# Squares for the RMS sums: added in f32 by VectorE for the MLP's output and for part of x, instead of one TensorE matmul per chunk

### What does this kernel compute?

```python
def rmsnorm(x, g):
    xf = x.astype(jnp.float32)
    y = xf * lax.rsqrt(jnp.mean(xf * xf, axis=-1, keepdims=True) + RMS_EPS)
    return (y * g.astype(jnp.float32)).astype(x.dtype)

def hybrid_layer(x, c, ...):
    h = rmsnorm(x, g_mix_pre) * (1.0 + scale_m[:, None]) + shift_m[:, None]
    ...                                    # attention, pooling and convolution of h, merged
    y = merged @ w_out
    x = x + gate_m[:, None] * rmsnorm(y, g_mix_post)
    h2 = rmsnorm(x, g_ff_pre) * (1.0 + scale_f[:, None]) + shift_f[:, None]
    y2 = jnp.square(jax.nn.relu(h2 @ w_ff1)) @ w_ff2
    return x + gate_f[:, None] * rmsnorm(y2, g_ff_post)
```

### What was edited?

For the MLP's output (all tiles) and for x in "f1" of tiles 2 and 3 and in "p1" of tiles 0 and 1 of the second layer, ScalarE writes the squares of chunks 0 to 6 in f32; VectorE adds them, chunk by chunk, and the last of its six adds writes bf16. TensorE then does two ones-matmuls for the tile: of that sum, and of the bf16 square of chunk 7. The adds of x are placed one unit after the squares, those of the MLP's output in the unit of the chunk. ScalarE writes x's squares into two f32 slots and waits for the add of two chunks earlier. A few entries of the tables move by up to six units. The semaphores' declarations are left out.

```diff
@@ -180,18 +180,18 @@
 U_F2 = (102, 182)
 U_QKV = (198, 210)
 U_END = 222
-RES_AT = {("mix", 0): (11, 1), ("mix", 1): (19, 1), ("mix", 2): (41, .75), ("mix", 3): (52, .75),
-          ("ff", 0): (119, .75), ("ff", 1): (130, .75), ("ff", 2): (199, 1), ("ff", 3): (207, 1)}
-SQY_AT = {("mix", 0): (0, 1), ("mix", 1): (8, 1), ("mix", 2): (30, 1), ("mix", 3): (38, 1)}
+RES_AT = {("mix", 0): (11, 1), ("mix", 1): (19, 1), ("mix", 2): (41, .75), ("mix", 3): (52, 0.75),
+          ("ff", 0): (119, .75), ("ff", 1): (130, .75), ("ff", 2): (198, 1), ("ff", 3): (207, 1)}
+SQY_AT = {("mix", 0): (0, 1), ("mix", 1): (8, 1), ("mix", 2): (24, 1), ("mix", 3): (38, 1)}
 SQX_AT = {("f1", 0): (12, 1), ("f1", 1): (21, 1), ("f1", 2): (42, .75), ("f1", 3): (54, .75),
-          ("p1", 0): (120, .75), ("p1", 1): (133, .75), ("p1", 2): (200, 1), ("p1", 3): (211, 1)}
-STAT_AT = {("f1", 0): 20, ("f1", 1): 29, ("f1", 2): 53, ("f1", 3): 65,
-           ("p1", 0): 131, ("p1", 1): 144, ("p1", 2): 209, ("p1", 3): 219}
-RSTD_AT = {("mix", 0): 10, ("mix", 1): 18, ("mix", 2): 40, ("mix", 3): 48,
+          ("p1", 0): (120, .75), ("p1", 1): (131, 0.75), ("p1", 2): (200, 1), ("p1", 3): (211, 1)}
+STAT_AT = {("f1", 0): 20, ("f1", 1): 29, ("f1", 2): 56, ("f1", 3): 65,
+           ("p1", 0): 132, ("p1", 1): 145, ("p1", 2): 209, ("p1", 3): 219}
+RSTD_AT = {("mix", 0): 9, ("mix", 1): 18, ("mix", 2): 38, ("mix", 3): 48,
            ("f1", 0): 21, ("f1", 1): 30, ("f1", 2): 54, ("f1", 3): 66,
            ("f4", 0): 118, ("f4", 1): 121, ("f4", 2): 198, ("f4", 3): 200,
-           ("p1", 0): 132, ("p1", 1): 145, ("p1", 2): 210, ("p1", 3): 220}
-MULT_AT = {("f1", 0): (27, 2), ("f1", 1): (31, 2), ("f1", 2): (62, 1.25), ("f1", 3): (68, 1.25),
+           ("p1", 0): 132, ("p1", 1): 145, ("p1", 2): 210, ("p1", 3): 221}
+MULT_AT = {("f1", 0): (27, 2), ("f1", 1): (31, 2), ("f1", 2): (63, 1.25), ("f1", 3): (68, 1.25),
            ("p1", 0): (140, 1.25), ("p1", 1): (146, 1.25), ("p1", 2): (215, 2), ("p1", 3): (221, 8)}
 MODU_AT = {("f1", 0): (28, 2), ("f1", 1): (32, 2), ("f1", 2): (63, 1.25), ("f1", 3): (69, 1.25),
            ("p1", 0): (141, 1.25), ("p1", 1): (147, 1.25), ("p1", 2): (216, 2)}
...
@@ -236,7 +236,8 @@
         v = u - 1 - U_F2[hf]
         if 0 <= v < 15:
             k, tl = ff2_order(l, hf)[v]
-            return "f4", hf * 2 + tl, k
+            return ("f4", hf * 2 + tl, {KD - 2: 0, KD - 1: KD - 1}[k]) if k >= KD - 2 else None
         if u == (U_F1[1] + 1, U_QKV[0])[hf]:
             return "f4", hf * 2 + 1, 7
     return None
...
@@ -369,6 +370,18 @@
             return relus[2] if hf == 0 and i < LATE_RELU and i % 2 else relus[i % 2]
+        sqf = (relus[0], relus[1])
+        sum_bf, last_sq = sqx[:, 0:2, :], sqx[:, 2:4, :]
+        sum_x = sqx[:, 0:2, :].rearrange("p n t -> p (n t)").bitcast(F32)
+        sqx_f = [sqx[:, 2 + 2 * i:4 + 2 * i, :].rearrange("p n t -> p (n t)").bitcast(F32) for i in range(2)]
+        def x_added(nl, what, t):
+            return t >= 2 if what == "f1" else t < 2 and nl > 0
         def aT(kc, tl):
             at = (16 + 2 * kc, 2 * (kc - 16), 2 * kc)[0 if kc < 16 else 1 if kc < 24 else 2]
             return view(M, (at + tl) * K1, K1, BF16)
...
@@ -479,6 +495,11 @@
                 e.wait_ge(merged_ready.sem, merged_ready[l, KD - 1, NT - 1])
             else:
                 e.wait_ge(x_ready.sem, x_ready[l, "mix", 1, KD - 1])
+        def square_slot(l, t, k):
+            added = [at for at in ff2_order(l, t // 2) if 0 < at[0] < KD - 1]
+            return added.index((k, t % 2)) % 2
         def tables(l):
...
@@ -516,15 +537,29 @@
             def x_stats(nl, what, t):
                 out, full = open_bank(("st", nl, what, t), 6 if what == "p1" else 7)
-                for k in range(KD):
-                    e.wait_ge(sqx_ready.sem, sqx_ready[nl, what, t, k])
-                    mm = e.matmul(out[:], lhsT=ones_bf[:], rhs=sqx[:, k, :], start=k == 0, stop=k == KD - 1)
+                first = KD - 2 if x_added(nl, what, t) else 0
+                for k in range(first, KD):
+                    if first and k == first:
+                        e.wait_ge(sum_x_ready.sem, sum_x_ready[nl, what, t, k])
+                    else:
+                        e.wait_ge(sqx_ready.sem, sqx_ready[nl, what, t, k])
+                    mm = e.matmul(out[:], lhsT=ones_bf[:], rhs=sqx[:, k, :], start=k == first, stop=k == KD - 1)
                 mm.then_inc(full, 1)
             def y_stats(l, what, t, k):
                 b = 6 + t % 2 if what == "f4" else (5, 6, 6, 7)[t]
                 if k == 0:
                     open_bank(("st", l, what, t), b)
+                if what == "f4" and k == 0:
+                    e.wait_ge(sum_ready.sem, sum_ready[l, t, KD - 2])
+                    e.matmul(ps[b][:], lhsT=ones_bf[:], rhs=sum_bf[:, t % 2, :], start=True, stop=False)
+                    return
+                if what == "f4":
+                    e.wait_ge(sqf_ready.sem, sqf_ready[l, t, k])
+                    e.matmul(ps[b][:], lhsT=ones_bf[:], rhs=last_sq[:, t % 2, :], start=False, stop=True).then_inc(
+                        banks.full[b], 1)
+                    return
                 e.wait_ge(sqy_ready.sem, sqy_ready[l, what, t, k])
                 n = sqy_ready.at.get((l, what, t, k), 1) - 1
                 mm = e.matmul(ps[b][:], lhsT=ones_bf[:], rhs=sqy[:, n % 3, :], start=k == 0, stop=k == KD - 1)
...
@@ -785,16 +820,27 @@
                     if last_x_stats[0]:
                         e.wait_ge(*banks.filled(last_x_stats[0]))
                     last_x_stats[0] = ("st", nl, what, t)
+                    if what == "p1" and nl > 0 and t % 2 == 0:
+                        e.wait_ge(*banks.filled(("st", nl - 1, "f4", t + 1)))
                 if what == "f1":
                     e.wait_ge(x_ready.sem, x_ready[nl, "mix", t, k])
                 elif nl > 0:
                     e.wait_ge(x_ready.sem, x_ready[nl - 1, "ff", t, k])
                 elif k % 4 == 0:
                     e.wait_ge(x_start[t][k // 4].sem, x_start[t][k // 4][0])
-                e.activation(out=sqx[:, k, :], in_=src[:, k, :], func=AF.Square).then_inc(
+                dst = sqx[:, k, :]
+                if x_added(nl, what, t) and k < KD - 1:
+                    dst = sqx_f[k % 2] if k > 0 else sum_x
+                    if k >= 3:
+                        e.wait_ge(sum_x_ready.sem, sum_x_ready[nl, what, t, k - 2])
+                e.activation(out=dst, in_=src[:, k, :], func=AF.Square).then_inc(
                     sqx_ready.sem, sqx_ready.mark((nl, what, t, k)))
             def square_y(l, what, t, k):
+                if what == "f4":
+                    square_to_sum(l, t, k)
+                    return
                 n = sqy_ready.n
                 if n >= 3:
                     old = squared_y[n - 3]
...
@@ -807,6 +853,27 @@
                 e.wait_ge(*banks.released(key))
                 e.activation(out=sqy[:, n % 3, :], in_=y_of(what, t, k), func=AF.Square).then_inc(
                     sqy_ready.sem, sqy_ready.mark((l, what, t, k)))
+            summed = []
+            def square_to_sum(l, t, k):
+                if k == 0:
+                    e.wait_ge(h_ready.sem, h_ready[l, "f1", 3, KD - 1] if t < 2 or l == DEPTH - 1 else
+                              h_ready[l + 1, "p1", 1, KD - 1])
+                    dst = xr[:, t % 2, :]
+                elif k == KD - 1:
+                    e.wait_ge(*banks.filled(("st", l, "f1", 3) if t < 2 or l == DEPTH - 1 else ("st", l + 1, "p1", 1)))
+                    dst = last_sq[:, t % 2, :]
+                else:
+                    dst = sqf[square_slot(l, t, k)]
+                    if len(summed) >= 2:
+                        e.wait_ge(sum_ready.sem, sum_ready[summed[-2]])
+                    summed.append((l, t, k))
+                e.wait_ge(*banks.released(("y2", l, t // 2, k, t % 2)))
+                e.activation(out=dst, in_=y_of("f4", t, k), func=AF.Square).then_inc(
+                    sqf_ready.sem, sqf_ready.mark((l, t, k)))
             def reciprocal_root(nl, what, t):
...
@@ -1390,8 +1457,32 @@
                 e.tensor_tensor(out=aT(kc, tl), in0=relu_of(hf, i), in1=relu_of(hf, i), op=ALU.mult).then_inc(
                     a_ready.sem, a_ready.mark((l, hf, i)))
+            def sum_squares(l, t, k):
+                if k == 0 or k == KD - 1:
+                    return
+                acc = xr[:, t % 2, :]
+                e.wait_ge(sqf_ready.sem, sqf_ready[l, t, k])
+                if k > 1:
+                    e.wait_ge(sum_ready.sem, sum_ready[l, t, k - 1])
+                if k == KD - 2:
+                    e.wait_ge(*banks.filled(("st", l, "f1", 3) if t < 2 or l == DEPTH - 1 else ("st", l + 1, "p1", 1)))
+                slot = square_slot(l, t, k)
+                e.tensor_tensor(out=sum_bf[:, t % 2, :] if k == KD - 2 else acc, in0=acc, in1=sqf[slot], op=ALU.add).then_inc(
+                    sum_ready.sem, sum_ready.mark((l, t, k)))
```

(20 more changed lines are left out.)

### What does the profiler show before the change?

The page is one execution under the profiler, slowest core; times in us unless marked ns, Lnnn a source line. Parts: engine busy times, 40 slices in busy tenths (PEclk is TensorE's granted clock), DMA queues, the critical chain, the costliest instruction groups (busy, mean ns, idle before and its releaser), DMA issues.

```text
span 2156.8 us, 30904 instructions; the slowest of 8 cores (2150.1 to 2156.8 us)
## 1 busy us (share of the span) xinstructions
PE 2038.9 (95%) x9833; PEld 948.5 (44%) x10032; DVE 1137.9 (53%) x1637; ACT 1051.2 (49%) x1791; POOL 273.8 (13%) x270
## 2 busy tenths in 40 slices
PE   0889999999999999999998999999999999999995
PEld 0344444444444444444444444444444444444442
DVE  4366866777577500651047776666757751045204
ACT  2578997222486511452137799822237752133211
POOL 5002122111000010001120112211100001100010
PEclk9999999999999999999999999999999999999998
DMA  9605124979457787697750422175743677759772
GB/s 156 153 1 50 11 21 50 110 95 118 108 118 125 98 76 74 117 184 75 74 98 40 40 21 21 19 101 67 97 119 98 118 118 75 71 109 195 79 78 78
DMA packets 274666, 186.40 MB, mean 86 GB/s; under 512 B 219856, under 2 KB 262992, under 8 KB 267984
## 3 DMA queue, kind: packets, MB, share of 16 engines
q0 software_dynamic: 265360, 123.91, 49.4%
q1 hardware_dynamic: 9152, 60.50, 8.4%
HBM read 283.12 MB, written 25.17 MB: 143 GB/s over the span
## 4 chain that ended last, share of the span: by engine, by line
PE 82%; DVE 5%; DMA 4%; ACT 4%; issue 4%; POOL 0%; DVEq 0%; another core or an unknown queue 0%; ACTq 0%; SPq 0%; POOLq 0%
PE ps L726 20%; PE ps L715 19%; PE ps L674 14%; PE ps L651 5%; PE ps L585 5%; PE ps L636 5%; PE ps L689 5%; PE ps L575 3%; DMA ring<-w_in 2%; PE ps L551 2%; PE ps L704 2%; DMA ring<-w_ff 1%; ACT H L857 1%; DVE xr L1236 1%; PE ps L530 1%
## 5 line engine op out<-in xcount | busy, mean ns | idle before, releaser
L726 PE MATMUL ps<-M,ring 128*128 128x512 bf16 x2007 | 449.3, 379 | 2.3
L715 PE MATMUL ps<-H,ring 128*128 128x512 bf16 x2008 | 445.3, 379 | 5.1 <-DMA ring<-w_ff 2.9
L909 ACT ACTIVATE X<-ps,bias_sb 128x512 bf16<-128x512 f32 (+3 forms) x640 | 366.4, 626 | 37.2 <-PE ps L636 15.6
L674 PE MATMUL ps<-H,ring 128*128 128x512 bf16 x1506 | 359.6, 379 | 2.0 <-ACT Y L995 0.4
L715 PEld LDWEIGHTS ps<-H,ring 128*128 128x128 bf16 x2048 | 200.2, 98 | 244.7 <-issue 4.0
L726 PEld LDWEIGHTS ps<-M,ring 128*128 128x128 bf16 x2048 | 200.4, 98 | 241.6
L995 ACT ACTIVATE Y<-ps 128x512 f32<-128x512 f32 x192 | 113.9, 597 | 294.7 <-PE ps L674 294.6
L1390 DVE TENSOR_TENSOR M<-bias_sb 128x512 bf16<-128x512 f32 x128 | 88.3, 690 | 316.9 <-ACT bias_sb L1021 316.4
L864 ACT ACTIVATE Y<-ps 128x512 f32<-128x512 f32 x100 | 59.2, 592 | 371.3 <-PE ps L726 371.3
L651 PE MATMUL ps<-X,M 128*128 128x512 bf16 (+3 forms) x634 | 220.1, 347 | 11.6 <-ACT X L909 5.5
L674 PEld LDWEIGHTS ps<-H,ring 128*128 128x128 bf16 x1536 | 150.0, 98 | 181.5 <-issue 1.3
(11 more groups left out here) (136 smaller groups left out, 2217.5 us busy)
## 6 DMA issues: line engine op xcount, KB each, us to landing
ring<-w_ff POOLq DMA_DIRECT2D x64, 1024.0 KB, 10.9
X<-w_ada POOLq DMA_DIRECT2D x20, 1024.0 KB, 10.2
ring<-w_in POOLq DMA_DIRECT2D x64, 256.0 KB, 8.7
xmix<-M SPq DMA_DIRECT2D x4, 2048.0 KB, 10.9
xff<-X SPq DMA_DIRECT2D x4, 2048.0 KB, 6.9
X<-xmix SPq DMA_DIRECT2D x4, 2048.0 KB, 14.4
ring<-w_in POOLq DMA_DIRECT2D x6, 1024.0 KB, 22.5
X<-xT SPq DMA_DIRECT2D x4, 1024.0 KB, 12.6
```

The source lines that it names most:

```text
L674: mm = e.matmul(out[:], lhsT=k8(s)[:, k, b * 128:(b + 1) * 128], rhs=H[:, t, k, :], start=k == 0, stop=k == KD - 1)
L715: mm = e.matmul(out[:], lhsT=k8(s)[:, k, cc * 128:(cc + 1) * 128], rhs=H[:, hf * 2 + tl, k, :], start=k == 0, stop=k == KD - 1)
L726: mm = e.matmul(out[:], lhsT=k32(s)[:, kc, :], rhs=aT(kc, tl), start=kc == 0, stop=kc == 31)
L909: e.activation(out=PT[:, n % 8, off:TT], in_=ps[n % 3][:, off:TT], func=AF.Exp, bias=bias_sb[:, g, h, j:j + 1], scale=0.125).then_inc(bank ...
```

### How fast was the old version?

| | before |
|---|---|
| median of 3 runs | 2159.61 us (2156.28 to 2160.1) |
| the profiled execution's own time | 2158.36 us |
| span of its slowest core (core 6) | 2156.8 us |
| PE busy | 2038.9 us, 95% of the span, 9833 matmuls |
| DVE busy | 1137.9 us, 53% |
| ACT busy | 1051.2 us, 49% |
| granted clock of TensorE, mean of a core | 0.991 to 0.993 of full speed |

### What did the forecast say?

The prediction took TensorE to bound the MLP, where the change acts. It summed -18 us for matmuls, +5 for waits and +1 for weights to -12 us: 2147.5 us, range 2141 to 2154.

### Did it help?

Faster: a run takes 0.53% less time than it did.

The kernel with the change takes 2146.84 us (median of 4 runs, 2145.01 to 2148.86) against 2158.4 us before: a ratio of 0.9947, 95% interval 0.993 to 0.9964. That is 11.4 us less.

A forecast was written before the change was run, and what follows sets the result against it.

The forecast's parts named there:

- The matmuls: Over 14 tiles of y2 and x: 84 ones-matmuls fewer at 0.22 us of TensorE each, a gain of 18 us.
- VectorE's adds cost 0.69 us each; those of the MLP's output are free: 84 VectorE adds of 0.69 us; the 48 for y2 fall where VectorE is idle and cost nothing.
- I take 2.5 us of TensorE waiting there in each layer, 5 us.: In "f1", beside the first MLP matmul: TensorE waits as VectorE's adds of x fall behind, 5 us lost.
- Why VectorE was late: In "f1": tile 2's sum, made after unit 56, idles ScalarE and VectorE; tile 3's is due two units after its last add.
- May grow by 1 us.: TensorE's one wait for weights, 2.9 us, may grow by 1 us, as x's store starts later against TensorE.

### Why was the prediction right in its time and wrong in two of its terms?

The prediction said 2147.5 us, 12 us less: 18 us gained by 84 ones-matmuls, 5 us lost by TensorE waiting for the sum of x's squares of tile 3 ("f1", ahead of the MLP), 1 us lost to weights. Measured: 2146.84 us, 11.4 us less by the ratio. The main cause of the gain is as forecast: 84 x 0.216 = 18.1 us of TensorE, which bounds the MLP, is gone. Two terms were wrong by 6 to 8 us each and nearly cancelled: what the adds of x cost TensorE was taken too small, and what the moved entries of the tables gain was left out. Where the gain lies and where TensorE would wait were right; that the total came within 1 us is luck. (A unit is one step of the list of TensorE work by which all engines are ordered.)

- **The matmuls.** Right. In the second MLP matmul of tiles 0 and 1, 12 fewer shortened each layer's stage from 113.7 to 111.2 us. The trace has 0.216 us from one matmul to the next; the 0.22 of the prediction is busy time divided by a count in which some records are missing. The Trainium skill, "TensorE: Matmul & The Clock Gate", section "Wait — 56ns, not 53.3ns?", states 215.7 ns for 512 columns at 2.4 GHz; the trace agrees.
- **VectorE's adds cost 0.69 us each; those of the MLP's output are free.** Right: 0.68 to 0.69 us, and TensorE was busy for 100.0 of 100 us beside them. With these adds alone and the tables of the change the kernel took 0.9933 of the time before, 14.5 us less. The Trainium skill, "VectorE: DVE Perf Modes", section "Why `tensor_tensor` can't do 2×_2P or 4×", says why an operation on two tensors cannot read two elements of one tensor through both read ports: the second tensor takes the second port. No run here shows the ports; they show that an add takes as long as a relu's square of the same size.
- **"I take 2.5 us of TensorE waiting there in each layer, 5 us."** The wait was in the place forecast, but this term was too small by more than half. TensorE waited 4.1 us in each layer for tile 3's sum. After each of these waits it ran at half clock for a while (0.43 us from matmul to matmul for some 7 to 14 matmuls, granted clock 0.69 from 700 to 704 us), about 2 us more. This first MLP matmul of tiles 0 and 1 took 119.0 and 119.3 us in the two layers in place of 113.1 us, its 524 matmuls at 0.216 us: 12.1 us lost in both. With x's adds alone and the tables of the change the kernel took 1.0001 of the time before: what 36 matmuls gave, and what the tables gave, was all lost in these waits and the slow stretches behind them.
- **Why VectorE was late.** The prediction named two causes: ScalarE held at unit 54, where it asks for tile 2's sum that TensorE now makes only after unit 56, and tile 3's sum due two units after its last add. Both are real. With the hold taken away (TensorE makes that sum after unit 54) the wait fell from 4.1 to 2.8 us on the four cores whose clock was full there, so the hold makes about a third of it; on the other four TensorE itself came 0.9 us late, at a granted clock of 0.81 for some 5 us, and waited 2.0 us. With tile 3's sum due four units later the wait vanished.
- **What the later due date brought.** The wait was gone, but 4.8 us a layer came back as TensorE waiting for PSUM banks. The prediction did not see the cause of that: the change puts the product of tile 2 (VectorE) in the same unit as the modulation that reads it (ScalarE), and the two engines went in lockstep, 2.79 us a unit against TensorE's 1.73. With the tables moved and no add at all the lockstep is there too and costs 0.5 us a layer, so it takes the adds' lag and the lockstep together to hold TensorE. With the sum due later and the modulation one unit later, the kernel took 0.9911 of the time before (0.9882 to 0.9939), 19 us less, with every add in place. There VectorE is busy for 18.9 of 20 us and TensorE never waits for it in "f1": its load alone was not the limit. What the modulation one unit later does without the later due date was not tried.
- **The tables.** The prediction gave the moved entries no term of their own. Alone they took the time to 0.9972 (0.9957 to 0.9986), 6 us less by the ratio, but only 3.8 us less (2152.3 to 2148.5) on the four cores whose granted clock was the same in both kernels. The output projection became 2.2 and 1.8 us shorter in the two layers, in part because the ones-matmuls there no longer wait for ScalarE's squares, and the stage with q, k, v 2.0 us; the first MLP matmul of tiles 0 and 1 became 0.6 us longer in each. With the change the first three are there in full, 6.1 us, and this is what covered the too small term of the waits. Which entries give it stays open.
- **"May grow by 1 us."** Missed, and small: the wait for weights was 2.9 us on the slowest core before and 0.6 us on the slowest core after. Another core of the kernel before has none, so this is of the size by which cores differ.

Summed over the stages of both layers, against the kernel before: -18.1 us for the matmuls; +11.7 in the first MLP matmul of tiles 0 and 1 (119.0 and 119.3 us where 115.9 less 12 matmuls is 113.3; the 12.1 above counts 0.2 us a layer that the kernel before lost too); +1.5 in that of tiles 2 and 3 in the first layer (1.1 us shorter where 12 matmuls fewer are 2.6; 0.9 of it is the wait for the sum of x ahead of the next layer); -4.0 in the output projections; -2.1 in the stage with q, k, v of the first layer beyond its 12 matmuls. That is -11.0 us, against 11.4 measured.

### What carries over to other kernels?

When work moves to an engine that is already 83 to 94% busy, as VectorE was here, ask first in which unit its result is due and how far back in program order it is produced: here the load fitted, and the due date, with the hold before it, cost 6 us a layer. Then look at pairs of a producer on one engine and its consumer on another that also pass the main work to and fro: here, in the same unit, they went in lockstep, and each showed a regular idle time (1.49 us in every 2.79) that named the other. That was nearly free without the adds (0.5 us a layer) and cost 4.8 us a layer once the adds had made VectorE late. Moved table entries are a change of their own and deserve a term of their own. And when a ratio comes from the slowest core, compare the cores whose clock was the same in both kernels as well: for the tables it made 3.8 us of 6.

### What did the runs show of the hardware?

After each 4.1 us wait of TensorE came a stretch at the lower level, 1.2 GHz (0.43 us from matmul to matmul instead of 0.216), for some 7 to 14 matmuls, on all eight cores and in both layers. It began between 1.9 us before the end of the wait and 1.2 us after it. Core 7 shows it behind the first wait, which ends at 697.86 us:

```profile
698.00:700.00 2.00, 2.00 (x8) 0.83 (x8) 0.92 (x2) 1.59 (x3) 0.00 (x0) 0.76 0.99 426
700.00:702.00 2.00, 2.00 (x6) 0.73 (x5) 1.29 (x2) 0.51 (x2) 0.00 (x0) 0.50 0.90 385
702.00:704.00 2.00, 2.00 (x10) 0.83 (x8) 0.69 (x2) 1.21 (x2) 0.00 (x0) 0.89 0.02 4
```

(Busy time by stretch of the kernel after, core 7; the granted clock is the number before the DMA share.) With x's adds alone, where the same waits stand, it came on all eight cores and in both layers again. Five waits of 0.5 to 1.6 us with 8 matmuls between them, 4.8 us in all (tile 3's sum due later), brought no such stretch on any core; after waits of 2.0 and 2.8 us (the hold taken away) it came in 2 of 16 cases. So a wait of 4.1 us cost more than its length here, by about 2 us. The Trainium skill, "TensorE: Matmul & The Clock Gate", section "What's actually happening", says that a gate passes only part of the 2.4 GHz clock's pulses, by how busy TensorE has been lately; the trace agrees in both levels. Unexpected too: in the version with the sum due later and the modulation one unit later, four cores of one die ran at a mean granted clock of 0.89 for 20 us although TensorE was never idle there: the clock stood at 0.81, between the two levels, for some 5 to 10 us at a time. Such stretches stand in the MLP of six of the eight traces, each time on the four cores of one die alone, and in neither trace of the two kernels compared. Their price is seen where nothing waits: the first MLP matmul of tiles 0 and 1 took 115.5 to 115.9 us on that die and 113.1 on the other. What lowered the clock was not tried.
